# x tiles 513 columns wide, the convolution's inputs projected one token ahead, two tiles convolved first

**Profile.** The page is one execution under the profiler, slowest core; times in us unless marked ns, Lnnn a source line. Parts: engine busy times, 40 slices in busy tenths (PEclk is TensorE's granted clock), DMA queues, the critical chain, the costliest instruction groups (busy, mean ns, idle before and its releaser), DMA issues.

```text
span 3233.4 us, 53896 instructions; the slowest of 8 cores (3212.7 to 3233.4 us)
## 1 busy us (share of the span) xinstructions
PE 3089.1 (96%) x18688; PEld 1506.6 (47%) x18688; DVE 1565.2 (48%) x2252; ACT 964.2 (30%) x1277; POOL 1362.0 (42%) x1049
## 2 busy tenths in 40 slices
PE   7969999999889879999999999999999999999998
PEld 3435555555455434444444444444444444444443
DVE  2227667766786654343443343444434443444333
ACT  1127767776666621111111111111121111111110
POOL 0004455654699932442443434424434334244230
PEclk9989999999999989999999999999999999999999
DMA  9897877788886464434435434444354344343532
GB/s 179 167 219 177 200 174 168 187 174 193 201 202 164 144 146 151 166 121 156 140 98 182 144 108 167 130 140 152 92 184 137 110 171 137 128 154 100 181 110 72
DMA packets 366262, 495.33 MB, mean 153 GB/s; under 512 B 174256, under 2 KB 290992, under 8 KB 363568
## 3 DMA queue, kind: packets, MB, share of 16 engines
q1 hardware_dynamic: 228224, 355.81, 34.8%
q0 software_dynamic: 55168, 83.38, 13.7%
q10 hardware_dynamic: 82608, 52.71, 6.7%
HBM read 437.29 MB, written 99.61 MB: 166 GB/s over the span
## 4 chain that ended last, share of the span: by engine, by line
PE 81%; POOL 7%; DMA 5%; issue 2%; SPq 2%; DVE 2%; ACT 1%; POOLq 0%; ACTq 0%; DVEq 0%
PE ps L884 37%; PE ps L896 19%; PE ps L927 9%; PE ps L857 7%; PE ps L985 3%; DMA a_Vt<-vs 3%; PE ps L924 3%; PE ps L955 2%; POOL a_yst L1481 2%; POOL a_ct L1466 1%; POOL a_ct L1470 1%; DMA qs<-a_st 1%; DMA a_win<-w_in 1%; POOL a_t L1468 1%; POOL a_t L1464 1%
## 5 line engine op out<-in xcount | busy, mean ns | idle before, releaser
L927 PE MATMUL ps<-a_xT,a_win 128*128 128x512 bf16 x2624 | 609.7, 384 | 57.9 <-DVE a_hb L1297 19.3
L884 PE MATMUL ps<-c_x1T,a_win 128*128 128x512 bf16 (+1 forms) x2816 | 620.4, 377 | 0.0
L884 PE MATMUL ps<-c_x1T,c_wr 128*128 128x512 bf16 (+1 forms) x2784 | 613.8, 377 | 0.0
L1027 ACT ACTIVATE c_sg<-ps 128x512 f32<-128x512 f32 x352 | 210.0, 597 | 1252.3 <-PE ps L884 1251.9
L1222 DVE TENSOR_TENSOR c_hTlo<-ps,c_sg 128x512 bf16<-128x512 f32 x320 | 221.1, 692 | 739.5 <-PE ps L884 726.3
L1097 ACT ACTIVATE a_PT<-ps 128x1024 bf16<-128x1024 f32 x384 | 387.5, 1024 | 142.8 <-PE ps L955 131.5
L1410 POOL TENSOR_TENSOR c_sc<-c_sc,mhalf 128x1 f32<-128x1 f32 x128 | 78.9, 616 | 832.1 <-DVE c_sc L1139 831.4
L884 PEld LDWEIGHTS ps<-c_x1T,a_win 128*128 128x128 bf16 x2816 | 273.7, 98 | 326.7
L884 PEld LDWEIGHTS ps<-c_x1T,c_wr 128*128 128x128 bf16 x2784 | 270.6, 98 | 323.0
L1330 DVE TENSOR_TENSOR a_PT<-a_PT,a_et 128x1024 bf16<-128x1024 bf16 x384 | 349.9, 924 | 130.9 <-ACT a_PT L1097 128.5
L927 PEld LDWEIGHTS ps<-a_xT,a_win 128*128 128x128 bf16 x2624 | 253.1, 99 | 342.8 <-issue 81.9
(11 more groups left out here) (127 smaller groups left out, 3048.9 us busy)
## 6 DMA issues: line engine op xcount, KB each, us to landing
a_win<-wgu SPq DMA_DIRECT2D x176, 512.0 KB, 3.8
c_wr<-wgu SPq DMA_DIRECT2D x174, 512.0 KB, 3.8
a_Vt<-vs SPq DMA_DIRECT2D x256, 192.0 KB, 4.7
yo<-c_ob POOLq DMA_DIRECT2D x63, 512.0 KB, 3.4
a_xT<-xt POOLq DMA_DIRECT2D x25, 1024.0 KB, 16.9
a_Kp<-ks ACTq DMA_DIRECT2D x16, 1024.0 KB, 12.5
a_Vt<-vs SPq DMA_DIRECT2D x64, 240.0 KB, 6.3
vs<-a_vst SPq DMA_DIRECT2D x72, 192.0 KB, 8.6
```

Source lines behind the costliest of these rows:

```text
L884: mm = e.matmul(pp[u][:, g, cols], lhsT=wr[wr_slot(gi)][:, g, k, :], rhs=x1T[:, k, cols], start=k == 0, stop=k == 7, skip_group_check=True)
L927: mm = e.matmul(bank(b)[:, 0:6 if i < 0 else 512], lhsT=win[:, cb, k, j * 128:(j + 1) * 128], rhs=rhs, start=k == 0, stop=k == 7, skip_gro ...
L1027: e.activation(out=sg[f % 2][:], in_=pp[u][:, 0, :], func=AF.Silu).then_inc(s_sg, 1)
```

**Old kernel.**

- time, median of 3 runs: 3233.66 us
- profiled execution: its time, and its span on the slowest core: 3235.0 us, 3233.4 us
- TensorE (PE) busy: 3089.1 us, 96%
- VectorE (DVE) busy: 1565.2 us, 48%
- ScalarE (ACT) busy: 964.2 us, 30%
- GpSimd (POOL) busy: 1362.0 us, 42%
- mean granted TensorE clock, core 0: 0.985
- chain that ended last: PE 81%, POOL 7%, DMA 5%

**Reference program.**

```python
p = x @ w_in                      # columns: q | k | v | u | gate_b | gate_c, 512 each
attn = mixed_dilated_attention(q, k, v)        # 8 heads, three dilations
h = gate_c * u
c = conv_w[0] * h[t-1] + conv_w[1] * h[t] + conv_w[2] * h[t+1]   # per channel, zero padded
conv = gate_b * c
mix = concat(rms(attn, g_attn), rms(conv, g_conv)) @ w_o
x = LN1(ALPHA * x + mix)
x = LN2(ALPHA * x + (silu(x @ w_gate) * (x @ w_up)) @ w_down)
```

**Modification.** The host makes x tiles of 513 columns (the 513th is the next tile's first token, or zeros at the end of a prompt). gate_c and u are projected from columns 1 to 512, gate_b, k, v and q from 0 to 511, so that h is one token ahead and y of a tile is complete. gsave and the two single-column operations go. The third term of the convolution is one operation on VectorE instead of two on GpSimd. The weights of the convolution are loaded at the start, tiles 0 and 1 are convolved in the opening, and the last stage has 6 tiles instead of 8. RATE goes from 1.23 to 1.34. The zero fill and the load of the exponent table come two or three tiles earlier in the sequence.

```diff
-RATE, HOLD = 1.23, 30
+RATE, HOLD = 1.34, 30
-XSEQ = [(0, n) for n in range(2, 10)] + [(1, n) for n in range(2, 12)] + [(0, n) for n in range(2, 10)]
+XSEQ = [(0, n) for n in range(2, 10)] + [(1, n) for n in range(2, 12)] + [(0, n) for n in range(4, 10)]
-WLATE = {4: (5,), 5: (3,), 6: (4,)}
-YLATE = 4
+YLATE = 6
...
             elif kind == "gb":
-                self.defer(1, "ym", p)
+                self.defer(3, "ym", p)
                 self.defer(YLATE, "sty", p)
...
+        elif item[0] == "conv":
+            self.defer(2, "cvd", *item[1:])
...
+        for j in range(4):
+            self.product("gcE", 0, 0, j, -1)
+            self.product("uE", 0, 0, j, -1)
+        self.tick()
+        yield
+        for i in range(2):
+            yield from self.conv_steps(i)
...
-                if k == 20 and i == 0:
+                if k == 40 and i == 0:
                     self.tl.append(("xl", NXT))
-                if i == 6 and k == 5:
+                if i == 3 and k == 5:
                     self.tl.append(("etl",))
-                if i in WLATE and k == 9:
-                    for cb in WLATE[i]:
-                        self.tl.append(("wl", cb))
...
-            if 4 <= i <= 5:
-                self.tl.append(("zero", i - 4))
+            if 2 <= i <= 3:
+                self.tl.append(("zero", i - 2))
...
-                            rhs = xe[:, k, :] if i < 0 else xs[:, k, :]
+                            ahead = 1 if kind in ("gc", "u") else 0
+                            rhs = xe[:, k, :] if i < 0 else xs[:, k, ahead:ahead + 512]
...
+                elif t[0] == "cvd":
...
+                    w.wait_ge(s_cv, 3 * n)
+                    e.scalar_tensor_tensor(out=c, in0=hb[P1.ctile[i] % 2][:, j, 2:514], scalar=cwt[:, 3 * j + 2:3 * j + 3], in1=c, op0=ALU.mult, op1=ALU.add).then_inc(s_cd, 1)
...
             w_load(0)
+            w_load(5)
+            w_load(3)
+            e.dma_start(out=xe[:].rearrange("p k n -> p (k n)"), in_=xe_d).then_inc(s_xe, 16)
+            w_load(4)
             x_load(2)
...
-                    w.wait_ge(s_cv, k + 3)
-                    e.tensor_scalar(out=t0[:], in0=h[:, j, 2:515], scalar1=cw(2), scalar2=0.0, op0=ALU.mult, op1=ALU.add).then_inc(s_cv, 1)
-                    w.wait_ge(s_cv, k + 4)
-                    e.tensor_tensor(out=c, in0=c, in1=t0[:], op=ALU.add).then_inc(s_cv, 1)
...
-                    e.tensor_tensor(out=byr(yst[s][:, 1:513]), in0=byr(g[:, 1:513]), in1=res(cv[:, 1:513]), op=ALU.mult).then_inc(s_ym, 1)
-                    if n > 2:
-                        w.wait_ge(s_ym, 3 * (k - 1))
-                        e.tensor_tensor(out=yst[s][:, 0:1], in0=gsave[:, j, :], in1=cv[:, 0:1], op=ALU.mult).then_inc(s_ym, 1)
-                        w.wait_ge(s_ym, 3 * k + 2)
-                    else:
-                        e.tensor_copy(out=yst[s][:, 0:1], in_=cv[:, 0:1]).then_inc(s_ym, 1)
-                    e.tensor_copy(out=gsave[:, j, :], in_=g[:, 512:513]).then_inc(s_ym, 1)
+                    w.wait_ge(s_cd, k + 1)
+                    e.tensor_tensor(out=byr(yst[s]), in0=byr(g), in1=res(cv), op=ALU.mult).then_inc(s_ym, 1)
```

More of the change, by code:

```diff
@@ L125, in tile_steps @@
         c, n = XSEQ[i]
[L126 to L129, removed]
         if i < NKV:
@@ L204, in proj_steps @@
                 yield
-            if 4 <= i <= 5:
-                self.tl.append(("zero", i - 4))
-            if i == NKV + 5:
+            if 2 <= i <= 3:
+                self.tl.append(("zero", i - 2))
+            if i == NKV + 4:
                 self.tl.append(("wr01", 0))
@@ L576, in build_nc @@
     w_in_d = dt("w_in", [6, 8, 128, 512], F32, kind="ExternalInput").ap()
-    xe_d = dt("xe", [128, 48], F32, kind="ExternalInput").ap()
-    xt_d = dt("xt", [NKV, 8, 128, 512], F32, kind="ExternalInput").ap()
+    xe_d = dt("xe", [128, 32], F32, kind="ExternalInput").ap()
+    xt_d = dt("xt", [NKV, 8, 128, 528], F32, kind="ExternalInput").ap()
     w_gu_d = dt("w_gu", [NF, 4, 128, 512], F32, kind="ExternalInput").ap()
@@ L627, in build_nc @@
     ar = lambda name, n, shape, dtp: ring(end1, "a_" + name, n, shape, dtp)
-    xT = ar("xT", NXT, [8, 512], BF16)
+    xT = ar("xT", NXT, [8, 514], BF16)
     stt = a("st", [128, NST, 512], BF16)
@@ L633, in build_nc @@
     gcs = ar("gcs", 2, [512], F32)
[L634 to L640, removed]
+    hb = ar("hb", 2, [4, 514], F32)
+    hedge = a("hedge", [128, 4, 4], F32)
+    hkeep = a("hkeep", [128, 4, 2], F32)
+    ct = ar("ct", 2, [512], F32)
+    gbp = ar("gbp", 2, [512], F32)
+    t0 = a("t0", [128, 512], F32)
+    yst = ar("yst", NYST, [512], BF16)
     et = a("et", [128, 3 * 4, 512], BF16)
@@ L665, in build_nc @@
     for i in range(3):
-        off = spans["a_xT"][0] + 8192 * ((NSEQ - 3 + i) % 3)
-        spans["xT%d" % i] = (off, off + 8192)
+        off = spans["a_xT"][0] + 8224 * ((NSEQ - 3 + i) % 3)
+        spans["xT%d" % i] = (off, off + 8224)
     spans["st0"] = (spans["a_st"][0], spans["a_st"][0] + 4096)
@@ L674, in build_nc @@
     vm_t, = over(("a_Y2", "a_Y2"), ("vm", [128, 2, 768], BF16))
-    vm_u, xe = over(("a_A2", "a_A2"), ("vmu", [128, 2, 768], BF16), ("xe", [128, 8, 6], BF16))
+    vm_u, xe = over(("a_A2", "a_A2"), ("vmu", [128, 2, 768], BF16), ("xe", [128, 8, 4], BF16))
     vmt = [t[:, i] for t in (vm_t, vm_u) for i in range(2)]
     fw0, fw1 = over(("Kp0", "Kp0"), ("fw0", [128, 4, 512], F32))[0], over(("Kp1", "Kp1"), ("fw1", [128, 4, 512], F32))[0]
-    fx0, fx1 = over(("a_hb", "a_hb"), ("fx0", [128, 4, 512], F32), ("fx1", [128, 4, 512], F32))
+    fx0, fx1 = over(("a_hb", "a_hb"), ("fx0", [128, 4, 513], F32), ("fx1", [128, 4, 513], F32))
     x2a, x2b = over(("xT0", "xT0"), row("x2a"), row("x2b"))
@@ L718, in build_nc @@
     st_no = tally(P2.st_list)
-    n_ym = 3 * len(P1.gb_use)
+    n_ym = len(P1.gb_use)
     s_const = {k: sem("in_" + k) for k in ("vld", "cw", "gc", "et", "lnp1", "lnp2")}
@@ L755, in build_nc @@
     s_ym = sem("y_op_done")
+    s_keep = sem("h_kept")
+    s_cd = sem("conv_third_added")
     s_wos = sem("wo_scaled")
@@ L925, in _ @@
                         else:
-                            rhs = xe[:, k, :] if i < 0 else xs[:, k, :]
-                            mm = e.matmul(bank(b)[:, 0:6 if i < 0 else 512], lhsT=win[:, cb, k, j * 128:(j + 1) * 128], rhs=rhs, start=k == 0, stop=k == 7, skip_group_check=True)
+                            ahead = 1 if kind in ("gc", "u") else 0
+                            rhs = xe[:, k, :] if i < 0 else xs[:, k, ahead:ahead + 512]
+                            mm = e.matmul(bank(b)[:, 0:4 if i < 0 else 512], lhsT=win[:, cb, k, j * 128:(j + 1) * 128], rhs=rhs, start=k == 0, stop=k == 7, skip_group_check=True)
                     if half == 1:
@@ L1029, in _ @@
             for half, f in ((0, fx0), (1, fx1)):
-                e.dma_start(out=f[:], in_=xt_d[XSEQ[0][1] - 2, 4 * half:4 * half + 4].rearrange("k p t -> p k t")).then_inc(s_fx[half], 16)
+                e.dma_start(out=f[:], in_=xt_d[XSEQ[0][1] - 2, 4 * half:4 * half + 4, :, 0:513].rearrange("k p t -> p k t")).then_inc(s_fx[half], 16)
             for half, f in ((0, fx0), (1, fx1)):
                 w.wait_ge(s_fx[half], 16)
-                e.activation(out=xT[0][:, 4 * half:4 * half + 4, :], in_=f[:], func=AF.Copy).then_inc(s_x0a if half == 0 else s_x0b, 16)
+                e.activation(out=xT[0][:, 4 * half:4 * half + 4, 0:513], in_=f[:], func=AF.Copy).then_inc(s_x0a if half == 0 else s_x0b, 16)
             for t in P1.tl:
@@ L1044, in _ @@
                         g = P1.g_use[p]
-                        nt = 6 if kind == "gcE" else 512
+                        nt = 4 if kind == "gcE" else 512
                         if g >= 2:
@@ L1051, in _ @@
                         if k >= 2:
-                            w.wait_ge(s_ym, 3 * (k - 1))
-                        e.activation(out=byr(gbp[k % 2][:, 1:513]), in_=res(bank(b)), func=AF.Copy).then_inc(s_evA, 1)
+                            w.wait_ge(s_ym, k - 1)
+                        e.activation(out=byr(gbp[k % 2]), in_=res(bank(b)), func=AF.Copy).then_inc(s_evA, 1)
                     elif kind == "v":
@@ L1088, in _ @@
                     g0 = c * 4096 + (n - 2) * 512
-                    lo, hi = 1 if n == 2 else 0, 513 if n == 9 else 512
-                    w.wait_ge(s_ym, 3 * (P1.gb_use[p] + 1))
-                    e.dma_start(out=ys[j, :, g0 - 1 + lo:g0 - 1 + hi], in_=yst[s][:, lo:hi]).then_inc(s_yst[s], 16)
+                    w.wait_ge(s_ym, P1.gb_use[p] + 1)
+                    e.dma_start(out=ys[j, :, g0:g0 + 512], in_=yst[s]).then_inc(s_yst[s], 16)
                 elif t[0] == "exp":
@@ L1268, in _ @@
                     if k >= 2:
-                        w.wait_ge(s_cv, 5 * P1.cv[P1.ctiles[k - 2], 3])
+                        w.wait_ge(s_cd, P1.cv[P1.ctiles[k - 2], 3])
                     if k == 0:
@@ L1273, in _ @@
                     w.wait_ge(s_evD, P1.evD[edge_u])
```

(65 more changed lines are left out.)

**Forecast.** TensorE's work was taken as nearly unchanged, with only its idle time in the first 1200 us able to move; gains of 18 + 5 + 18 + 11 = 52 us gave 3182 us, range 3160 to 3210.

**Effect.** The kernel now needs 1.1% less time.

The kernel after takes 3197.35 us (median), against 3233.66 us before: 36.3 us less. The ratio is 0.9886, with a 95% interval of 0.987 to 0.9902. It is faster, by a little over 1%. Both kernels also have executions near 3700 us, in which the cores of one die run at a lower granted clock; they are left out of every comparison.

What follows compares the result with a forecast made beforehand.

Steps and rivals of the forecast that it cites:

- the class (within 2%): Whole kernel: a time within 2% of the kernel before was given a chance of 0.71.
- The sum of 52 us: Whole kernel: total forecast gain, 18 + 5 + 18 + 11 us.
- The opening gives 18 us of waiting and 5 us of clock: Opening: 18 of 27 us of TensorE's waits come back, and some 5 us of slower clock behind them.
- the two waits named: Opening: TensorE waits 14.0 us for a staging buffer and 12.8 us for an evacuation of v.
- GpSimd off the path gives 18 us in the last stage: Last stage: convolutions drop from some 8.4 to 5.0 us each, GpSimd stops setting the pace; 18 us gained.
- VectorE, with one operation more and 9% more attention steps, takes a third of it back: Last stage: of about 27 us idle only 18 us is gained, as VectorE gets a 0.8 us operation and more steps.
- 11 us of the wait behind the last product go: After the last product: GpSimd's lag holds up the exponentials, TensorE busy 6.17 of 20 us; 11 us should go.
- the raised rate of attention was taken to cost nothing but work on VectorE: Attention schedule: 9% more attention steps per product were counted only as added load on VectorE.

**Why the prediction was right, and where it was off.**

The forecast was 3182 us (3160 to 3210); measured are 3197.35 us, a ratio of 0.9886. The direction, the class (within 2%) and the range held. The sum of 52 us was 16 us too large, and that the range held is in part luck: one loss was not foreseen at all, and two of the terms came out near their size for another reason than the one given.

Phase 1 is measured by two moments, the first attention step and the first matmul of the feed-forward part, each as the median of the 8 cores.

**The main cause is the relief of GpSimd, above all the third term's move to VectorE.** With that term alone put back on GpSimd, in the otherwise changed kernel, the ratio is 0.9969 instead of 0.9886: 26.8 of the 36.3 us are gone (some 7 us either way). The new convolution alone (third term on VectorE, no single columns), in the old order, gives 0.9933, 21.7 us; the new order adds the other 14.6 us. GpSimd was busy 36.8 of 40 us in the last stage and is busy 21 to 27 now; it held 7% of the chain that ended last and holds none.

**"The opening gives 18 us of waiting and 5 us of clock"**: right in the sum. The first attention step comes at 226.5 us, with 43.1 us more work ahead of it than when it came at 207.8: 24.4 us gained, and 4.7 us of it (in the mean of the cores) is lost again in a new wait for v right behind that step. The split was off: the two waits named, for a staging buffer and for an evacuation of v, fell from 24.8 us to 3.2 us in the mean of the cores (up to 50 us behind that step), and the slower clock had cost little ahead of it (48 matmuls behind the 14.0 us wait took 12.65 us, where 64 take 14.05 us in the kernel after, so some 2 us). The reason given, weights moved ahead and more work to hide bytes under, is a part of it: with the zero fill and the exponent table alone back in their late place, the step comes 15.2 us later, and with only these two moved early in the kernel before, 8.3 us sooner. So they are 8 to 15 us of the gain, and the prediction gave their move no part. Nor did it give GpSimd one: with the third term on GpSimd the step comes 11.4 us later. GpSimd also issues the loads of x, and in that trace they go out 9 and 13 us later; that this is the whole path of the delay is read from the trace, and was not tried apart.

**"GpSimd off the path gives 18 us in the last stage"**: supported. TensorE's waits for the evacuations of u and of gate_c, which stood behind GpSimd, were 23.7 us in all of phase 1 on the profiled core (19.3 and 4.4) and are 6.3 us after.

**"VectorE, with one operation more and 9% more attention steps, takes a third of it back"**: the size came out, the reasoning did not. The third was taken from 27 us, all of TensorE's idle time in seven stretches, of which the waits for the two evacuations were at most 23.7 us. Leaving the third term out of the kernel altogether takes only some 5 us off. And VectorE did not get more to do: its busy time is 1563.7 us with the third term on GpSimd and 1541.7 us with it on VectorE, in the same order, although 64 operations of 745 ns, 47.7 us, came to it. GpSimd's operations had been slowing VectorE's, and there are fewer of them. In the old order the new convolution leaves VectorE at 1568.1 us, against 1565.2 us before.

**"11 us of the wait behind the last product go"**: too large. One wait of 11.5 us for the exponential became one of 6.3 us for the accumulation. ScalarE still stands 5.19 us at that point for y from GpSimd. Some 5 us were gained, 6 fewer than forecast.

**The step that failed: the raised rate of attention was taken to cost nothing but work on VectorE.** This is where most of the 16 us went. The schedule deals attention steps between products, and a quarter of the keys is released to it when their last tile is projected. The start of attention and the release of the last quarter both came 24 products later, so in both kernels 217 full products lie between them (counted in the kernels' schedules). At 1.23 steps a product 266 of the 288 steps of the first three quarters had been dealt by then; at 1.34 all 288 were, two products before the release. Three products ran without a step, and the load of the keys was issued only 10 us before its use: one wait of 9.9 us (8.3 to 9.9 us on the 8 cores), then matmuls at a granted clock of 0.89 of full speed. With the new convolution at the old rate and order there is no such wait. With the last two unconvolved tiles moved ahead of the last convolved one, so that the keys are complete 12 products sooner at the same rate, this wait is gone, the feed-forward part starts 14.6 us sooner and the slowest core's span falls from 3195.6 to 3184.0 us. Timed, the ratio goes to 0.9866; its interval overlaps that of 0.9886, so the size of this term rests on the traces. Waits for v grew too, from 4.5 to 8.0 us in the mean of the 8 cores (0 to 10.2 us before, 0 to 16.0 us after); most of the growth is the wait behind the first attention step.

Together, before to after: 24.4 us from the opening and 13.3 us from the rest of phase 1, where 23 and 29 us were forecast. The 10 us for keys and the 6 us not gained behind the last product make up the 16 us of the rest; smaller terms on either side, the waits for v among them, are not accounted for one by one.

**What to carry to other kernels.**

When the start of a stage is put off and its rate raised to make up for it, recount how far its supplier is ahead at the new rate: here 288 attention steps instead of 266 were dealt in the 217 products up to the last keys, and three quarters of the keys last for 288. A saturated elementwise engine that also issues loads can cost twice, once as pace-setter and once as late issuer; look at what else stands in its order before pricing a relief. And bulk transfers with no hurry of their own (here a zero fill and the load of a table, moved together) should not fall just ahead of the first consumer of the same DMA engines: their place was worth 8 to 15 us.

**What the runs showed of the hardware.**

**A busy GpSimd slows some operations of VectorE and not others.** VectorE's multiply of the exponentials by the table has two SBUF inputs. Its group from 260 to 880 us, in the kernel before, the kernel after, and the kernel with the third term on GpSimd:

```profile
L1330 DVE TENSOR_TENSOR a_PT<-a_PT,a_et 128x1024 bf16<-128x1024 bf16 x265 | 234.7, 899 | 93.2 <-ACT a_PT L1097 91.6
```

```profile
L1343 DVE TENSOR_TENSOR a_PT<-a_PT,a_et 128x1024 bf16<-128x1024 bf16 x277 | 213.2, 783 | 117.4 <-ACT a_PT L1100 115.3 <-issue 0.3
```

```profile
L1336 DVE TENSOR_TENSOR a_PT<-a_PT,a_et 128x1024 bf16<-128x1024 bf16 x277 | 243.8, 895 | 89.5 <-ACT a_PT L1100 87.7
```

For the same 277 multiplies, the third term on GpSimd costs VectorE 30.6 us (243.8 - 213.2) in this stretch alone. On the 8 cores the mean of one is 783 to 794 ns after and 890 to 900 ns with the third term on GpSimd. The mean is moved by single long ones, not by all: from 260 to 1120 us the shortest, median and longest are

```profile
L1343 DVE TENSOR_TENSOR a_PT<-a_PT,a_et x372: 674/692/1758, 261.4 to 1100.6; 128x1024 bf16<-128x1024 bf16 x186
```

after, and with the third term on GpSimd

```profile
L1336 DVE TENSOR_TENSOR a_PT<-a_PT,a_et x373: 675/693/3020, 260.6 to 1119.3; 128x1024 bf16<-128x1024 bf16 x187
...
L1303 DVE TENSOR_TENSOR a_hb<-ps,a_gcs x56: 676/682/695, 305.5 to 1113.7; 128x512 f32<-128x512 f32 x56
```

The second of these, which reads one input from PSUM and one from SBUF, stays at 676 to 695 ns in the same kernel. The third term's own operation on VectorE has two SBUF inputs, but it stands where GpSimd waits for it: its 64 uses take 737 to 753 ns.

The Trainium skill, SBUF — State Buffer, section "SBUF: two separate sides", says that VectorE and GpSimd share a port pair under an exclusive lock: a VectorE operation with two SBUF inputs and a GpSimd operation that reads SBUF exclude each other for a whole instruction. The traces agree: single multiplies are longer by about a microsecond or more (1758 against 692 ns in the kernel after), the size of GpSimd's own operations (means of 0.8 to 1.7 us with the third term there), and the operation that reads PSUM is untouched. The longest multiply, 2.3 us over the median, is longer than one such operation explains (the longest of them took 2.1 us).

**GpSimd's own operations vary too.** GpSimd's first operation of a convolution had a mean of 904 ns before (513 columns) and has 1217 ns after (512 columns), with 684 ns as its shortest. Its last, the product for y, went the other way, from 1750 to 1532 ns (1514 ns the shortest), so that the sum of a convolution is still the forecast 5.0 us. That VectorE's multiplies make the long ones is not shown by a run of its own.
